# One tangent of 1024 elements per gate in the recurrence: gates in pairs of PSUM banks

**Trace summary.** One profiled execution on the slowest core, in us unless ns is written; L12 is line 12 of the kernel. 1 busy time (PEld: TensorE's weight loads), 2 busy tenths in 40 slices (PEclk: granted clock), 3 DMA queues, 4 the chain that ended last, 5 costly groups with the idle time before them and its releaser, 6 DMA issues.

```text
span 2500.8 us, 36331 instructions; the slowest of 8 cores (2480.1 to 2500.8 us)
## 1 busy us (share of the span) xinstructions
PE 2217.1 (89%) x11288; PEld 1086.5 (43%) x11288; DVE 1747.2 (70%) x2069; ACT 1251.6 (50%) x2143; POOL 583.3 (23%) x960
## 2 busy tenths in 40 slices
PE   1685689888999975999989999998999899999996
PEld 1442434333444432455544555554444455555442
DVE  1675658886888876777759888872347988885234
ACT  2564778887888882345454444432114344443101
POOL 1000022211221100333241233224131223323222
PEclk9897799999999997999999999999999999999998
DMA  9636299999878448999863444446884444444784
GB/s 170 173 127 179 93 185 154 166 155 158 177 152 183 152 131 249 264 274 279 264 169 105 113 122 126 136 113 205 293 290 120 113 116 127 125 130 117 249 288 142
DMA packets 301163, 430.23 MB, mean 172 GB/s; under 512 B 82048, under 2 KB 208896, under 8 KB 300720
## 3 DMA queue, kind: packets, MB, share of 16 engines
q1 hardware_dynamic: 195504, 309.41, 41.6%
q0 software_dynamic: 105472, 118.50, 25.1%
HBM read 317.34 MB, written 131.18 MB: 179 GB/s over the span
## 4 chain that ended last, share of the span: by engine, by line
PE 68%; ACT 6%; issue 5%; DMA 3%; SPq 2%; DVE 2%; POOL 0%; DVEq 0%; ACTq 0%; POOLq 0%
PE ps L1616 23%; PE ps L831 12%; PE ps L1674 11%; PE ps L1646 7%; PE ps L1291 4%; PE ps L1300 4%; PE ps L808 2%; PE ps L1284 2%; SPq L1562 1%; PE ps L1310 1%; ACT LR L895 1%; PE ps L843 1%; ACT L895 1%; ACT L873 1%; PE ps L841 1%
## 5 line engine op out<-in xcount | busy, mean ns | idle before, releaser
L1616 PE MATMUL ps<-H,rgn 128*128 128x512 bf16 (+1 forms) x3520 | 635.7, 343 | 0.9 <-ACT DU L1760 0.5
L1616 PEld LDWEIGHTS ps<-H,rgn 128*128 128x128 bf16 x3520 | 300.1, 98 | 341.3 <-issue 5.3
L1949 POOL DMA_DIRECT2D PB<-P x480 | 254.4, 600 | 583.8 <-DVE P L1869 496.0
L1840 DVE SCALAR_TENSOR_TENSOR ACG<-DU,TAP,ACG 128x1008 f32<-128x1008 bf16 (+1 forms) x224 | 280.7, 1253 | 1.7
L1840 DVE SCALAR_TENSOR_TENSOR ACV<-DU,TAP,ACV 128x1008 f32<-128x1008 bf16 (+1 forms) x224 | 280.7, 1253 | 0.8
L1735 ACT ACTIVATE U<-ps 128x512 bf16<-128x512 f32 x240 | 142.0, 600 | 276.0 <-PE ps L1616 241.8
L1646 PE MATMUL ps<-UT,DG 128*128 128x512 bf16 x960 | 227.8, 395 | 19.5 <-DMA UT<-U 11.5
L1869 DVE SCALAR_TENSOR_TENSOR P<-ps,FBQ,GTG 128x512 bf16<-128x512 f32 x120 | 89.7, 747 | 146.5 <-ACT GTG L1779 96.8
L1646 PEld LDWEIGHTS ps<-UT,DG 128*128 128x128 bf16 x960 | 136.5, 146 | 98.6 <-issue 30.7
L1760 ACT ACTIVATE DU<-ps 128x512 bf16<-128x512 f32 x112 | 82.7, 742 | 155.2 <-PE ps L1616 155.0
L1788 ACT ACTIVATE JUNKN<-XR 128x1024 bf16<-128x1024 f32 x32 | 33.5, 1048 | 237.8 <-DVE XR L1900 237.8
(11 more groups left out here) (188 smaller groups left out, 3674.8 us busy)
## 6 DMA issues: line engine op xcount, KB each, us to landing
UT<-U SPq DMA_DIRECT2D x480, 70.1 KB, 2.3
gate_s<-GR SPq DMA_DIRECT2D x128, 256.0 KB, 8.6
GG<-gate_s SPq DMA_DIRECT2D x64, 512.0 KB, 6.8
DG<-dg_s SPq DMA_DIRECT2D x60, 512.0 KB, 4.7
rgn<-wu_s SPq DMA_DIRECT2D x44, 512.0 KB, 6.0
rgn<-wd_s SPq DMA_DIRECT2D x40, 512.0 KB, 7.0
wdh<-wd_s SPq DMA_DIRECT2D x40, 512.0 KB, 6.2
XA<-x SPq DMA_DIRECT2D x8, 2048.0 KB, 10.7
```

Of the source, the lines that this page charges most:

```text
L1616: ins = e.matmul(o, lhsT=panel[:, kc, wi * 128:wi * 128 + 128], rhs=rhs, start=kc == 0, stop=kc == 7)
L1840: ins = e.scalar_tensor_tensor(out=a, in0=src[:, r0 + lo:r0 + hi, c0 + dc:c1 + dc], scalar=w, in1=a, op0=ALU.mult, op1=ALU.add)
L1949: e.dma_start(out=PB[32 * g:32 * g + 32, p_chunk(k), 512 * p:512 * p + 512], in_=P[p_buffer(k)][p:128:4, g, :]).then_inc(*inc("p_dmax" if ...
```

**Starting point.**

| | us |
|---|---|
| median of 3 runs | 2502.63 (2496.58 to 2714.88) |
| profiled execution, its own time | 2502.3 |
| its span on the slowest core | 2500.8 |
| spans of the 8 cores | 2480.1 to 2500.8 |
| PE busy in the span | 2217.1 (89%) |
| DVE busy | 1747.2 (70%) |
| ACT busy | 1251.6 (50%) |

**Reference program.**

```python
u = dwconv1d(z_x, conv_w, conv_b)
r = sigmoid(einsum("bnhi,hij->bnhj", uh, ga_w) + ga_b)      # per head of 128 channels
i = sigmoid(einsum("bnhi,hij->bnhj", uh, gx_w) + gx_b)
log_a = -8 * r * softplus(-lam)
a = exp(log_a)
b = sqrt(-expm1(2 * log_a)) * (i * u)
h[t] = a[t] * h[t-1] + b[t]                                 # forward, and again backward
out = (h_f + h_b) * gelu(z_y)
```

**Modification.** Both gates of a whole segment now have two neighbouring banks each (0 and 1, 2 and 3). TensorE writes the two halves of a gate one after the other and reports once per gate; ScalarE reads both banks in one activation. The second segment's step stands after the third unit of the window, where its first half stood; nothing stands after the fifth unit.

```diff
-    ps = [nc.alloc_psum_tensor(f"ps{i}", [128, 512], F32) for i in range(8)]
+    ps2 = [nc.alloc_psum_tensor(f"ps{i}", [128, 2, 512], F32) for i in range(4)]
+    ps = [ps2[i // 2][:, i % 2, :] for i in range(8)]
...
-    SPLIT = (3, 5)
+    SPLIT = 3
...
-        def gate_step(n):
-            h, di, d, oi, hf = segment(n // 2)
+        def gate_step(g):
+            h, di, d, oi, hf = segment(g)
             gs = slice((d * 8 + h) * 128, (d * 8 + h + 1) * 128)
-            c0 = hf * TH + (n % 2) * TW
             q.wait_ge("l_ub", 4 * h + conv_order(h).index(hf) + 1)
-            b = 2 * (n % 2)
-            q.wait_ge("l_tanh", 2 * (n - 2) + 1)
-            e.matmul(ps[b][:], lhsT=GA[:, gs], rhs=LUB[:, c0:c0 + TW], start=True, stop=True).then_inc(*inc("l_gmm"))
-            q.wait_ge("l_tanh", 2 * (n - 2) + 2)
-            e.matmul(ps[b + 1][:], lhsT=GX[:, gs], rhs=LUB[:, c0:c0 + TW], start=True, stop=True).then_inc(*inc("l_gmm"))
+            for x, weights in enumerate((GA, GX)):
+                q.wait_ge("l_tanh", 2 * (g - 1) + x + 1)
+                for i in range(2):
+                    c0 = hf * TH + i * TW
+                    ins = e.matmul(ps2[x][:, i, :], lhsT=weights[:, gs], rhs=LUB[:, c0:c0 + TW], start=True, stop=True)
+                ins.then_inc(*inc("l_gmm"))
...
         for w in range(32):
             units = unit_list[w]
-            gate_step(4 * w)
-            gate_step(4 * w + 1)
-            for unit in units[:SPLIT[0]]:
+            gate_step(2 * w)
+            for unit in units[:SPLIT]:
                 beside(*unit)
-            gate_step(4 * w + 2)
-            for unit in units[SPLIT[0]:SPLIT[1]]:
+            gate_step(2 * w + 1)
+            for unit in units[SPLIT:]:
                 beside(*unit)
-            gate_step(4 * w + 3)
-            for unit in units[SPLIT[1]:]:
-                beside(*unit)
...
-        def tanh_step(n):
-            g = n // 2
+        def tanh_step(g):
             h, di, d, oi, hf = segment(g)
             r_, i_, a_ = LSET[g % 3]
...
-            q.wait_ge("l_gmm", 2 * n + 1)
-            e.activation(out=r_[:, ts_], in_=ps[b][:], func=AF.Tanh, bias=gab[:, d, h:h + 1], scale=0.5).then_inc(*inc("l_tanh"))
-            q.wait_ge("l_gmm", 2 * n + 2)
-            e.activation(out=i_[:, ts_], in_=ps[b + 1][:], func=AF.Tanh, bias=gxb[:, d, h:h + 1], scale=0.5).then_inc(*inc("l_tanh"))
+            for x, (dst, bias) in enumerate(((r_, gab), (i_, gxb))):
+                q.wait_ge("l_gmm", 2 * g + x + 1)
+                e.activation(out=dst[:].rearrange("p (i c) -> p i c", i=2), in_=ps2[x][:], func=AF.Tanh, bias=bias[:, d, h:h + 1],
+                             scale=0.5).then_inc(*inc("l_tanh"))
...
         for w in range(32):
             units = unit_list[w]
-            tanh_step(4 * w)
-            tanh_step(4 * w + 1)
+            tanh_step(2 * w)
             decay(2 * w)
             if on_act(2 * w):
                 decay_square(2 * w)
-            for kind, head, k, u in units[:SPLIT[0]]:
+            for kind, head, k, u in units[:SPLIT]:
                 if kind in ("gf", "gr"):
                     gate(kind, head, k, u)
-            tanh_step(4 * w + 2)
-            for kind, head, k, u in units[SPLIT[0]:SPLIT[1]]:
-                if kind in ("gf", "gr"):
-                    gate(kind, head, k, u)
-            tanh_step(4 * w + 3)
+            tanh_step(2 * w + 1)
             decay(2 * w + 1)
             if on_act(2 * w + 1):
                 decay_square(2 * w + 1)
-            for kind, head, k, u in units[SPLIT[1]:]:
+            for kind, head, k, u in units[SPLIT:]:
                 if kind in ("gf", "gr"):
                     gate(kind, head, k, u)
             root(2 * w)
```

More of the change, by code:

```diff
@@ L861, in act_l @@
         e = q.e
-        def tanh_step(n):
-            g = n // 2
+        def tanh_step(g):
             h, di, d, oi, hf = segment(g)
             r_, i_, a_ = LSET[g % 3]
-            b = 2 * (n % 2)
-            ts_ = slice((n % 2) * TW, (n % 2 + 1) * TW)
             q.wait_ge("l_h", g - 2)
@@ L879, in decay @@
             r_, i_, a_ = LSET[g % 3]
-            q.wait_ge("l_tanh", 4 * g + 4)
+            q.wait_ge("l_tanh", 2 * g + 2)
             e.activation(out=a_[:], in_=r_[:], func=AF.Exp, bias=cnegh[:, d, h:h + 1], scale=cnegh[:, d, h:h + 1]).then_inc(*inc("l_exp"))
@@ L1059, in cast @@
             if h > 0:
-                q.wait_ge("l_gmm", 4 * (8 * (h - 1) + 4 + pos) + 4)
+                q.wait_ge("l_gmm", 2 * (8 * (h - 1) + 4 + pos) + 2)
             e.tensor_copy(out=LUB[:, hf * TH:(hf + 1) * TH], in_=LU[:, hf * TH:(hf + 1) * TH]).then_inc(*inc("l_ub"))
@@ L1274, in pe_b @@
             if t < 2:
-                q.wait_ge("l_tanh", 254 + 2 * t)
+                q.wait_ge("l_tanh", 127 + t)
             if t == 8:
```

**Outcome.** Slower: a run takes 0.55% more time than it did.

| | before | changed |
|---|---|---|
| median, us | 2501.28 | 2513.22 |
| ratio to before | | 1.0055, 95% interval 1.0043 to 1.0066 |
| profiled execution, its own time | 2502.3 | 2513.37 |
| its span on the slowest core | 2500.8 | 2511.8 |

The kernel became 0.55% slower, about 14 us. One of the six executions of the changed kernel (2664.32 us) and two of the kernel before ran on a die with a lower clock; the ratio leaves them out.

What follows compares the result with a forecast made beforehand. TensorE was taken to set the recurrence's pace, in a loop with ScalarE. Per head, 1.5 + 0.5 + 2 x 1.0 less about 0.8 and some slack gave near 3 us, 22 us over 8 heads: 2525 us, range 2504 to 2552.

Steps and rivals of the forecast that it cites:

- The order's cost in the first window: Merge gates read after the second segment's tangents, decay and square hold back TensorE's units: 1.5 us later per head.
- The order's cost in the last window: In the window with the gelu units, ScalarE's new order was to lose perhaps 0.5 us more per head.
- the one on the gate banks: With one buffer per gate, the second gate needs both long tangents: 1 us more per stall, two stalls per head.
- The gain: On ScalarE, two long tangents for four short ones save some 0.1 us per segment, 6 to 9 us over 64 segments.

**Why the prediction was right, and where its sum was not.**

It forecast a small loss (22 us, 2525) for two reasons, ScalarE's new order and one buffer per gate, and one gain, the longer tangents. The kernel lost about 14 us (ratio 1.0055, 1.0043 to 1.0066). The direction and the range held; several terms did not.

**The main cause is ScalarE's new order, and that is shown.** In the changed kernel the second segment's decay (1.24 us) and, in the first and last window of a head, its square (1.24 us) stand ahead of merge gates that are ready, and the units that reuse the gates' banks wait. With decay and square alone put back behind those gates, and paired banks and long tangents kept, the kernel took 0.9975 of the time before (0.9960 to 0.9989) in place of 1.0055. With the new orders on both engines but the old banks and short tangents it took 1.0114 (1.0094 to 1.0135). What the order costs is mostly waiting: with decay and square put back, TensorE's idle time in the recurrence, from its first decay to its last, fell from 66 to 52 us and its busy time from 560.9 to 558.0 (mean of the cores). In the kernel before it was idle for as long as in the changed one and busy for 553.1. So the faster long tangents made up for the waiting, and what is left against the kernel before is busy time, much of it at half clock.

**The order's cost in the first window** was forecast at 1.5 us. The mechanism was right: in the profile a convolution unit starts at 738.19 us, held by a merge gate that ScalarE begins to read at 737.47 and whose products ended at about 732.7. It cost 1.0 us, from 21.3 to 22.3. In the new order with the old short tangents it cost 1.6 (22.9), so the longer tangents gave 0.6 back.

**The order's cost in the last window** was forecast at 0.5 us. It is none while the clock stays up (19.5 us, 19.6 before), though TensorE waits 2.8 us: TensorE used to wait later, for gelu units, and those waits fell from 18.1 to 5.4 us. It is 1.6 us in the 29 of 56 windows in which the granted clock fell to 0.50 for 3.4 us behind the wait. That is TensorE's clock, at half its rate. The prediction had no term for it. Ten unused products in the wait kept every last window at full clock and brought the kernel from 1.0055 to 1.0030 of before. The Trainium skill, TensorE: Matmul & The Clock Gate, section "The HAM clock gate (the "warmup" mystery)", says that the array's clock is halved by a gate that follows TensorE's activity; the rows agree (10 products in 3.4 us, then 17), and here a wait after which the clock fell was 2.17 us long, while one of 2.83 us elsewhere in the trace was followed by full clock, so the length of the wait alone did not decide it.

**The step that failed is the one on the gate banks:** as a gate has one buffer, the second gate's products need both long tangents, "some 2.3 to 2.4 us, so 1 us more", twice per head. They did start later, 2.27 us after the first tangent in place of 1.41. But the second window grew by 0.3 us only and the third shrank by 0.3. TensorE came later to units for which it used to wait for VectorE's evictions: 10.9 us of such waits became 2.6. That the one wait took the place of the other is read from these sums and not tested apart. With the merge gates put between the long tangents the banks stayed single-buffered, the wait for the first tangent was larger still (25.5 us, against 20.0 in the changed kernel and 17.6 before), and the kernel took 0.9983 of the time before.

**The gain was mis-sized.** Long tangents were taken to save 0.1 us per segment. ScalarE's busy time fell by 18.1 us, 0.28 us per segment: a long tangent holds it for 1.0 us, two short ones for 1.14. With the new order in both kernels, long tangents and paired banks took 1.0114 down to 1.0055, about 15 us. The Trainium skill, ScalarE: Activation LUTs, section "What `ACT_TABLE_LOAD` costs", gives an activation with a bias pointer 280 ns plus 0.833 ns per element; that makes an estimate of 707 and 1133 ns for the two sizes, and the traces have 0.70 and 1.11 us.

So 1.5 + 0.5 + 2.0 - 0.8 per head stands against +1.0 (first window), +0.3 and -0.3 (middle ones) and +0.8 (last, the mean of 19.5 and 21.2 less 19.6): 1.8 us, and 14 us over eight heads. The windows hold the saved ScalarE time already. That the forecast lay within 8 us of the result is partly luck: per head it had the first window 0.5 us too high, the gate banks 2.0 too high and the last window 0.3 too low, and then took off 0.8 for a saving that was larger.

That these 14 us equal the measured 14 is partly chance too. They are a sum of typical windows. In the profiled executions the recurrence became only 7.3 us longer: five heads grew by 1.5 to 1.7 us each, but the third grew by 0.5, and the fourth shrank by 0.8, most of all in its first window (24.3 to 22.8 us on average), where ScalarE waited less for stores of merge gates to land. Over the whole recurrence these waits fell from 8.8 to 2.2 us per core. In the last head 2.2 us more are lost before the first load of merge weights goes out (5.1 us after the first decay of the third window in place of 2.9). The first product of the merge on the recurrence's output comes 9.7 us later, and from there on both kernels take the same time within 2 us. The rest of the 14 us is not placed.

**What to carry to other kernels.**

When two instructions are merged or moved on an engine whose order is fixed, look at what stood between them. An eviction that frees a bank for TensorE belongs ahead of work whose result is wanted later, and here this order was worth more (1.0055 to 0.9975) than the merging (1.0114 to 1.0055). Do not sum waits alone: if TensorE is busier with the same instructions, look at the granted clock behind its waits.

**What was not expected of the hardware.**

- In the changed kernel 29 of 56 last windows had 3.4 us or more of half clock at or behind TensorE's wait, at a price of 1.7 us each. The length of the wait did not decide it: 24 of the 29 waits lasted 2.1 to 2.4 us, while 24 of the 27 with full clock behind them lasted 2.8. Where the old banks and short tangents had the new order, 55 of 56 windows had half clock, with waits of 2.9 to 3.9 us. Ten unused products in the wait left 0 of 56.
- In the third window the clock fell as often (35 of 64), and the window lasted 18.6 us either way: there TensorE had slack behind it.
- One activation over two neighbouring banks took 1.10 to 1.15 us for 1024 elements, as long as a root of 1024 from SBUF (1.14 us).
